# Expert items of 96 slots in fp32 on column halves and quarters, fed by 2 MB units

## The diff under test

Items have 96 slots. The first 64 are a stationary block that is loaded on two halves of the array's columns, each half streaming half of the weight columns; the other 32 are loaded on four quarters, each streaming a quarter. All of it is in fp32, and the high and low parts of weights, tokens and hidden values are gone, with the work of ACT, DVE and POOL on them. The hidden layer goes in chunks of 1024 columns (the last has 512). The units are 2 MB in a ring of seven, which takes the place of the ring and of the buffers for the parts. An expert can have up to three items.

```
-    MSPLIT = 3
-    SLOTS = P
+    MUNIT = 4096
+    SLOTS = 96
+    CHUNKS = [(c, min(1024, FF - c)) for c in range(0, FF, 1024)]
...
             link(ts(it_n[:, 0], ps[0:1, 2], float(SLOTS), 1.0, ALU.is_gt, ALU.add))
+            link(stt(out=it_n[:, 0], in0=ps[0:1, 2], scalar=float(2 * SLOTS), in1=it_n[:, 0], op0=ALU.is_gt, op1=ALU.add))
...
-                    wait_lo(sp, i, j - MRING)
-                    if order[j] == ("w2", 0, 0):
-                        sp.sem_inc(sem("m_turn"), 1)
+                    sp.wait_ge(sem("m_unit"), NU * i + (j - MRING + 1))
+                    sp.sem_inc(sem("m_turn"), 1)
                 sp.dma_start(moe_slot(j), src.rearrange("(k p) n -> p k n", p=P)) \
...
-                for b, kind in ((0, "w1"), (2, "w3")):
-                    for part in range(2):
-                        j = place[kind, g, part]
-                        wait_lo(pe, i, j)
-                        wh, wl = moe_split(j)
-                        three(bank[b + g % 2][:], [((XGH[:, 4 * part + k, :], XGL[:, 4 * part + k, :]),
-                                                    (wh[:, k, :], wl[:, k, :])) for k in range(4)],
-                              part == 0, part == 1).then_inc(sem("m_unit"), 1)
+            def tiled(b, n, xa, xb, w, first, last):
+                for h in range(2):
+                    mm(bank[b][64 * h:64 * h + 64, 0:n // 2], xa, w[:, n // 2 * h:n // 2 * (h + 1)], start=first, stop=last)
+                for q in range(4):
+                    ins = mm(bank[b + 1][blk(q), 0:n // 4], xb, w[:, n // 4 * q:n // 4 * (q + 1)], start=first, stop=last)
+                return ins
...
+            def hidden(i, kind, s):
+                pe.wait_ge(sem("m_s" if kind == "w1" else "m_g"), NC * i + s + 1)
+                k = 0
+                for u in units_of(kind, s):
+                    wait_slot(i, place[u])
+                    for r in range(unit_rows(u)):
+                        ins = tiled(0 if kind == "w1" else 2, CHUNKS[s][1], XG[:, k, 0:NS_A], XG[:, k, NS_A:SLOTS],
+                                    moe_slot(place[u])[:, r], k == 0, k == KD - 1)
+                        k += 1
+                    ins.then_inc(sem("m_unit"), 1)
...
             def item(i, more):
                 pe.wait_ge(sem("m_xg"), 2 * i + 2)
-                for s in range(NGM + 2):
-                    if s < NGM:
-                        hidden(i, s)
+                for s in range(NC):
+                    hidden(i, "w1", s)
+                    if s:
+                        turn(i, s - 1)
+                    else:
+                        scatter(i, 0)
+                    hidden(i, "w3", s)
...
+                    if s:
+                        down(i, s - 1)
+                turn(i, NC - 1)
+                if more:
+                    gather(i + 1)
+                down(i, NC - 1)
...
             nc.gpsimd.iota(io_i, [[1, P]], base=0, channel_multiplier=0).then_inc(sem("iota"), 1)
-            moe_pool(pool)
```

More of the change, by code:

```diff
@@ L44, in hybrid_kernel @@
     MRING = 7
-    MSPLIT = 3
-    SLOTS = P
-    NITEM = NE + TL * 2 // SLOTS
+    MUNIT = 4096
+    SLOTS = 96
+    CHUNKS = [(c, min(1024, FF - c)) for c in range(0, FF, 1024)]
     BIG = 1.0e6
@@ L367, in tmp_k @@
             return tmp[:, j % 2]
-        NI = NE + 3
-        NGM = FF // 512
+        NI = NE + TL * 2 // SLOTS
+        NC = len(CHUNKS)
         rw = sb("rw", [P, KD, NE])
@@ L393, in hybrid_kernel @@
         gate = table(2, NE)
-        rank = table(2, 2, NE)
+        rank = table(3, 2, NE)
         io_i = table(P).bitcast(i32)
         io = table(P)
+        io_slot = table(2 * P)
         it_n = table(4, NE)[0:1]
@@ L403, in hybrid_kernel @@
         OUTT = area(o_mix, 2, D)
[L404 to L418, removed]
-        order = []
-        for s in range(NGM + 2):
-            if s < NGM:
-                order += [("w1", s, 0), ("w1", s, 1), ("w3", s, 0), ("w3", s, 1)]
-            if s >= 2:
-                order += [("w2", s - 2, 0), ("w2", s - 2, 1)]
+        NS_A, NS_B = 64, 32
+        GSM = area(o_m, 768)
@@ new lines, in hybrid_kernel, with unit_rows, units_of @@
+        SGM = area(o_m + 768, 768)
+        GT = area(o_m + 1536, 6, P)
+        YS = area(o_m + 2304, 768)
+        XG = area(o_m + 3072, KD, SLOTS)
+        SEL = area(o_m + 3840, 2, 2 * P)
+        SG = area(o_m + 4352, 2, 2 * P)
+        SGT = area(o_m + 4864, 2 * TL)
+        assert o_ring + MRING * MUNIT <= o_m and table_at[0] <= o_ln, (table_at, o_ln)
+        def unit_rows(u):
+            kind, s, _ = u
+            return MUNIT // (D if kind == "w2" else CHUNKS[s][1])
+        def units_of(kind, s):
+            n = (CHUNKS[s][1] if kind == "w2" else D) // P // unit_rows((kind, s, 0))
+            return [(kind, s, part) for part in range(n)]
@@ L426, in hybrid_kernel @@
+        order = []
+        for s in range(NC):
+            order += units_of("w1", s) + units_of("w3", s)
+            if s:
+                order += units_of("w2", s - 1)
+        order += units_of("w2", NC - 1)
         NU = len(order)
-        assert NU % MRING == 0 and NU % MSPLIT == 0
+        assert NU % MRING == 0
         TURNS = NU // MRING
         place = {u: j for j, u in enumerate(order)}
-        turned = {place["w3", g + 1, 1]: g for g in range(NGM - 1)}
-        turned[place["w2", NGM - 3, 1]] = NGM - 1
@@ L435, in hybrid_kernel @@
         used = [len(range(r, len(units), RING)) if r < RING else 0 for r in range(MRING)]
-        NS = len(splits)
-        def moe_slot(j):
[L439 to L494, removed]
+        def spans(b, s):
+            n = CHUNKS[s][1]
+            if n == 1024:
+                return [(ps[:, b:b + 2, :].rearrange("p b n -> p (b n)")[:, 0:768], slice(0, 768))]
+            return [(bank[b][:, 0:n // 2], slice(0, n // 2)), (bank[b + 1][:, 0:n // 4], slice(n // 2, n // 2 + n // 4))]
@@ L496, in moe_sp, with turned @@
+        def turned(b, s):
+            n = CHUNKS[s][1] // 512 * 3
+            return ps[:, b:b + 2, :].rearrange("p b (f n) -> p (b f) n", n=P)[:, 0:n], n
+        def moe_slot(j):
+            return area(o_ring + (j % MRING) * MUNIT, MUNIT).rearrange("p (k n) -> p k n", k=unit_rows(order[j]))
         def moe_sp(sp):
             def load(e, i, j):
-                kind, g, part = order[j]
+                kind, s, part = order[j]
+                r0, n = P * unit_rows(order[j]) * part, P * unit_rows(order[j])
@@ L499, in load @@
                 if kind == "w2":
-                    r0 = 512 * g + 256 * part
-                    src = moe_w2[0][bass.ds(e, 1)][0, r0:r0 + 256, :] if e is not None else moe_w2[0, 0, r0:r0 + 256, :]
-                else:
-                    w = moe_w1 if kind == "w1" else moe_w3
-                    rows, cols = slice(512 * part, 512 * part + 512), slice(512 * g, 512 * g + 512)
-                    src = w[0][bass.ds(e, 1)][0, rows, cols] if e is not None else w[0, 0, rows, cols]
+                    w, rows, cols = moe_w2, slice(CHUNKS[s][0] + r0, CHUNKS[s][0] + r0 + n), slice(0, D)
+                else:
+                    w, rows, cols = moe_w1 if kind == "w1" else moe_w3, slice(r0, r0 + n), \
+                        slice(CHUNKS[s][0], CHUNKS[s][0] + CHUNKS[s][1])
@@ L506, in load @@
+                src = w[0][bass.ds(e, 1)][0, rows, cols] if e is not None else w[0, 0, rows, cols]
                 if i is not None:
-                    wait_lo(sp, i, j - MRING)
-                    if order[j] == ("w2", 0, 0):
-                        sp.sem_inc(sem("m_turn"), 1)
+                    sp.wait_ge(sem("m_unit"), NU * i + (j - MRING + 1))
+                    sp.sem_inc(sem("m_turn"), 1)
                 sp.dma_start(moe_slot(j), src.rearrange("(k p) n -> p k n", p=P)) \
@@ L530, in moe_act @@
         def moe_act(act, ln_act):
-            for j in range(MSPLIT):
-                moe_hi(act, None, j)
             for t in range(2):
@@ L542, in gather @@
                     act.wait_ge(sem("m_ga"), 2 * i + r + 1)
-                    act.activation(XGH[:, 4 * r:4 * r + 4, :], pk((7, 1)[r], 4, P), ACT.Copy).then_inc(sem("m_xh"), 1)
-            def item(i, more):
[L546 to L552, removed]
-                        act.wait_ge(sem("m_sgT"), i + 1 + 1)
[L554 to L560, removed]
@@ new lines, in gather, with gate_rows @@
+                    act.activation(XG[:, 4 * r:4 * r + 4, :], pk(r, 4, SLOTS), ACT.Copy).then_inc(sem("m_xg"), 1)
+            def gate_rows(i, s):
+                act.wait_ge(sem("m_tr"), NC * i + s + 1)
+                src, n = turned(4, s)
+                act.activation(GT[:, 0:n], src, ACT.Copy).then_inc(sem("m_gt"), 1)
+            def item(i, more):
+                for s in range(NC):
+                    act.wait_ge(sem("m_unit"), NU * i + place[units_of("w1", s)[-1]] + 1)
+                    act.wait_ge(sem("m_g"), NC * i + s + 1)
+                    for src, cols in spans(0, s):
```

(212 more changed lines are left out.)

## The program it belongs to

```
def swiglu(x, w1, w3, w2):
    return (jax.nn.silu(x @ w1) * (x @ w3)) @ w2

def moe_ffn(x, w_router, b_router, w1, w3, w2):     # x 256 x 1024
    logits = (x @ w_router + b_router).astype(jnp.float32)
    top_v, top_i = lax.top_k(logits, TOP_K)         # 2 of 8
    top_w = jax.nn.softmax(top_v, axis=-1)
    gate = jnp.sum(jax.nn.one_hot(top_i, N_EXPERTS) * top_w[..., None], axis=-2)
    out = gate[..., 0:1] * swiglu(x, w1[0], w3[0], w2[0])
    for e in range(1, N_EXPERTS):
        out = out + gate[..., e:e + 1] * swiglu(x, w1[e], w3[e], w2[e])
    return out                                      # w1, w3: 1024 x 3584; w2: 3584 x 1024
```

## Baseline

| | |
|---|---|
| median of three runs | 3051.92 us (3050.04 to 3056.1) |
| profiled execution, its own time | 3051.27 us |
| its span in the profile | 3049.5 us |
| busy: PE, PEld, DVE, ACT, POOL | 88%, 70%, 56%, 47%, 47% |
| weight units of the experts | 378 of 1024 KB |
| HBM over the span | 531.28 MB read, 175 GB/s |
| chain that ended last, by engine | PE 51%, POOL 21%, issue 13%, DVE 9%, ACT 4% |

### Profiler output for the unedited kernel

The page is one execution under the profiler, slowest core; times in us unless marked ns, Lnnn a source line. Parts: engine busy times, 40 slices in busy tenths (PEclk is TensorE's granted clock), DMA queues, the critical chain, the costliest instruction groups (busy, mean ns, idle before and its releaser), DMA issues.

```text
span 3049.5 us, 56340 instructions
## 1 busy us (share of the span) xinstructions
PE 2697.7 (88%) x22667; PEld 2132.1 (70%) x22667; DVE 1714.5 (56%) x2111; ACT 1436.2 (47%) x1971; POOL 1435.1 (47%) x697
## 2 busy tenths in 40 slices
PE   5995877877999999796777868999999999999998
PEld 3773666645777778484666657877878777787876
DVE  3027344454222222617334347978889788887886
ACT  2222344333222222343434335776767676777765
POOL 3333011122434334245101035786867868687785
PEclk9997777779999999897777688999999999999999
DMA  6540000021435353130000036999999999899993
GB/s 223 179 145 11 3 3 3 2 84 55 157 119 179 125 173 117 42 104 11 3 3 3 3 135 219 364 327 339 343 325 364 324 345 338 322 367 323 347 344 148
DMA packets 255372, 535.11 MB, mean 175 GB/s; under 512 B 9664, under 2 KB 83664, under 8 KB 250064
## 3 DMA queue, kind: packets, MB, share of 16 engines
q1 hardware_dynamic: 252048, 528.51, 48.7%
q10 hardware_dynamic: 3136, 3.85, 0.4%
HBM read 531.28 MB, written 1.05 MB: 175 GB/s over the span
## 4 chain that ended last, share of the span: by engine, by line
PE 51%; POOL 21%; issue 13%; DVE 9%; ACT 4%; DMA 1%; ACTq 0%; POOLq 0%; DVEq 0%; SPq 0%
POOL unit_lo L466 20%; PE bank L317 11%; PE bank L319 10%; PE bank L318 10%; PE bank L1802 2%; PE bank L1746 2%; DVE arena L1415 2%; PE bank L1759 2%; PE bank L1715 1%; PE bank L1610 1%; PE bank L1736 1%; PE bank L1778 1%; POOL w_lo L307 1%; PE bank L1786 1%; PE bank L1819 1%
## 5 line engine op out<-in xcount | busy, mean ns | idle before, releaser
L466 POOL TENSOR_TENSOR unit_lo<-arena,unit_hi 128x512 fp32r<-128x512 f32 x378 | 911.0, 2430 | 298.1 <-ACT unit_hi L454 297.5
L466 DVE TENSOR_TENSOR unit_lo<-arena,unit_hi 128x1536 fp32r<-128x1536 f32 x378 | 815.0, 2168 | 167.9 <-ACT unit_hi L454 167.5
L454 ACT ACTIVATE unit_hi<-arena 128x2048 fp32r<-128x2048 f32 x378 | 723.7, 1917 | 271.3 <-PE bank L319 271.2
L307 POOL TENSOR_TENSOR w_lo<-arena,w_hi 128x2048 fp32r<-128x2048 f32 x78 | 354.6, 4546 | 591.3 <-ACT w_hi L301 591.3
L317 PE MATMUL bank<-h_hi,w_hi 128*128 128x512 f32 (+1 forms) x1008 | 388.7, 386 | 48.6 <-DVE h_lo L1263 41.3
L317 PE MATMUL bank<-unit_hi,x_hi 128*128 128x512 f32 x1008 | 398.9, 396 | 13.6 <-POOL unit_lo L466 7.1
L319 PE MATMUL bank<-unit_hi,x_lo 128*128 128x512 f32 x1008 | 394.0, 391 | 0.0
L318 PE MATMUL bank<-unit_lo,x_hi 128*128 128x512 f32 x1008 | 393.2, 390 | 0.0
L319 PE MATMUL bank<-h_hi,w_lo 128*128 128x512 f32 (+1 forms) x1008 | 376.7, 374 | 0.0
L318 PE MATMUL bank<-h_lo,w_hi 128*128 128x512 f32 (+1 forms) x1008 | 374.4, 371 | 0.0
L317 PEld LDWEIGHTS bank<-h_hi,w_hi 128*128 128x128 f32 x1008 | 193.5, 192 | 115.1 <-issue 61.2
(11 more groups left out here) (310 smaller groups left out, 3957.1 us busy)
## 6 DMA issues: line engine op xcount, KB each, us to landing
arena<-in_moe_w_dram SPq DMA_DIRECT2D x378, 1024.0 KB, 5.1
arena<-in_w_mod_dram SPq DMA_DIRECT2D x48, 1024.0 KB, 5.0
arena<-in_ffn_w_dram SPq DMA_DIRECT2D x42, 1024.0 KB, 7.1
arena<-in_w_in_dram SPq DMA_DIRECT2D x26, 1024.0 KB, 6.1
arena<-in_w_out_dram SPq DMA_DIRECT2D x8, 1024.0 KB, 9.1
arena<-in_ctx_dram ACTq DMA_DIRECT2D x1, 1024.0 KB, 11.1
arena<-in_x_dram ACTq DMA_DIRECT2D x1, 1024.0 KB, 13.3
arena<-in_w_in_dram SPq DMA_DIRECT2D x2, 512.0 KB, 5.0
```

What stands on the lines that cost most here:

```text
L307: pool.tensor_tensor(lo, slot_view(splits[i][0]), hi, ALU.subtract).then_inc(sem("w_lo"), 1)
L454: act.activation(moe_split(j)[0], moe_slot(j), ACT.Copy).then_inc(sem("w_hi"), 1)
L466: eng.tensor_tensor(MWL[j % MSPLIT][:, cols], raw, MWH[j % MSPLIT][:, cols], ALU.subtract) \
```

## Measured

Change in run time: +5.6%.

The changed kernel takes 3226.0 us (median of four runs) against 3053.45 us: ratio 1.0559, 95% interval 1.0526 to 1.0592. It is slower by about 172 us.

The account below looks back on a forecast made before the run. The prediction took TensorE to bound the expert stage, transfers close behind. Blocks of 116 us and about 9 us of other work made 125 us an item; nine items saving 4.5 us each, 40 us, gave 3010 us, range 2945 to 3150.

Parts of the forecast that it names:

- the price of a block: Expert stage: a 128 x 1024 block of weights was to take 1.5 x 4 x 0.23 = 1.38 us on TensorE.
- the modulation with 40 groups of four quarters in 41.8 us: Modulation, kernel before: groups of four 512-column matmuls, 1.05 us each, taken to show column groups running beside each other.
- The sum: Expert stage, per item: 84 blocks 116 us, plus gather, transposes and scatter about 9 us, 125 us together.
- TensorE bounds the stage, with the transfers close behind: Expert stage before: TensorE busy 126.6 us of 130 at full clock, DMA at 0.94 moving 340 GB/s.
- the floor of 120 us: Expert stage transfers: an item's 44.04 MB at 367 GB/s were to take at least 120 us.
- Relief of ScalarE, VectorE and GpSimd: Removing their weight splitting was to release TensorE now and then; no size of its own given.
- The ways to the other side: Ways to a slower kernel: further items, or column groups that queue; slower had chance 0.44 in all.
- The first rival named: Number of items: experts with 97 to 128 tokens need a second; one costs 125 us, giving 3135 us; no own chance.
- The second, column groups that queue behind each other: Expert stage matmuls: column groups not running side by side, called worse than a further item; no size or own chance.
- the side to which 0.44 had been given: Whole kernel: the changed kernel is slower; chance 0.44, against faster 0.50 and within 0.2% 0.06.
- The clock and the end: Behind the last expert matmul (3018.6 us): the end was to be left as it is.

## Looking back

### Why the prediction was wrong

The forecast was 3010 us with a range of 2945 to 3150 us; the kernel takes 3226.0 us against 3053.45 us.

**The main cause.** Each time TensorE goes over from matmuls on two column halves to matmuls on four column quarters, or back, 0.144 us pass beyond the time that the columns take. The changed kernel does that twice in each of 92 blocks of an item: 184 x 0.144 us = 26.5 us an item, 238 us over nine items. With the matmuls of a 2 MB unit sorted by width, 42 such changes an item are left, and the kernel takes 3048.5 us in place of 3230.3 us, the same work being done. With both groups on halves, and so no such change between them, a block falls from 1.58 to 1.29 us.

**The step that failed: the price of a block.** The prediction took 1.5 x 4 x 0.23 = 1.38 us for a block of 128 x 1024 weights, as if groups of any width followed one another like passes of one kind. Measured is 1.58 us. The streaming itself was put too high: measured are 0.86 us for the halves and 0.43 us for the quarters, 1.29 us together. What is missing is a term for the two changes of width, 0.29 us a block. The row on which the price rested, the modulation with 40 groups of four quarters in 41.8 us, shows that column groups run beside each other. At 1.05 us a group it was already more than the 4 x 0.23 = 0.92 us that the prediction charged for 512 columns. And the trace of the kernel before holds the price that was put at nothing, because nearly every such group (line 1610) stands among matmuls on the whole width of the array (start us, us, what):

```profile
795.09 0.39 PE L318 MATMUL bank<-h_lo,w_hi 128*128 128x512 f32 x1
795.31 0.40 PE L319 MATMUL bank<-h_hi,w_lo 128*128 128x512 f32 x1
795.64 1.07 PE L1610 MATMUL bank<-arena,cs 128*32 128x512 f32 x8
796.63 0.50 PE L317 MATMUL bank<-g_hi,w_hi 128*128 128x512 f32 x1
796.97 0.39 PE L318 MATMUL bank<-g_lo,w_hi 128*128 128x512 f32 x1
```

By their starts, the matmuls on the whole width follow each other at 0.23 us. The one ahead of the group takes 0.33 us, the group 0.99 us where its columns need 0.86 us, and the one behind it 0.34 us: 0.34 us for going to quarters and back, an estimate of 0.17 us for each change.

The Trainium skill has the rule on its page "TensorEngine Tiling (Array Packing)", section "Tiling Modes", Key Properties: a change of the tiling mode, as opposed to the tile, drains TensorE. These traces agree as far as they go: groups of one width follow each other at 0.86 us for 512 columns, each change of width adds 0.144 us, and no stationary block is loaded ahead across it.

**The sum.** The prediction had 116 us of blocks and 9 us of other work, 125 us an item. Measured are 148.3 us: 108.4 us of streaming (76 x 1.29 + 16 x 0.645), 26.5 us of changes of width, and 13.4 us left over for the rest (gather, transposes, scatter, gaps), 4.4 us more than predicted. Against 129.1 us before, 19.2 us too much, nine times.

**TensorE bounds the stage, with the transfers close behind.** The first half was right and is so after the change: TensorE is busy 98 to 100 us of 100 at a granted clock of 1.00. The second half was wrong for the changed kernel: the floor of 120 us, from 367 GB/s with units of 1 MB, was no floor for units of 2 MB. With most of the quarters left out the transfers moved 407 GB/s, 108 us an item. This didn't decide the outcome, since the changed kernel draws about 300 GB/s.

**Relief of ScalarE, VectorE and GpSimd.** It came: VectorE's share fell from 56% to 25% and GpSimd's from 47% to 16%. But their waits had cost TensorE little: it was busy 126.6 us of 130 before.

**The ways to the other side.** The first rival named, a tenth item because an expert has 97 to 128 tokens, didn't come about: 189 units of 21 an item are nine items. The second, column groups that queue behind each other, is near the cause but not it: groups of one width do run together (two halves of 512 columns in 0.86 us, and four passes of 512 columns at 2.4 GHz are 0.853 us), and time is lost only between groups of two widths. So the outcome lay on the side to which 0.44 had been given, by a way that had no price.

**The clock and the end.** In the expert stage the clock didn't fall. Behind it the granted clock fell to 0.53 for six microseconds among matmuls that wait for each other, where it had been 1.00 before the change, and the end took 37.8 us in place of 30.6 us: 7.2 us of a loss of 174.7 us.

### What to carry to other kernels

When a matrix array is cut into column groups, count the changes of width as a term of its own, and sort the matmuls by width as far as the buffers allow: 142 changes an item fewer gave back 182 us here. A row that shows groups running side by side prices only that pattern. What a change of width costs stands in the starts of the instructions ahead of such a group and behind it; where no trace has both widths, measure one block of both. And a transfer rate read while another engine sets the pace is a lower bound of what the transfers can do, not a floor for the time.

### What the runs showed of the hardware that was not expected

- A change between column halves and column quarters costs about 0.144 us, whatever the length of the groups: 1.01 us in place of 0.86 us for 512 columns, 0.57 us in place of 0.43 us for 256, 0.36 us in place of 0.21 us for 128. Going from the whole width to quarters and back cost 0.34 us in the kernel before.
- Between groups of one width the next stationary blocks are loaded 0.22 us ahead of their matmul; at a change of width the loads begin only together with it.
- Without a change of width, fp32 matmuls on column groups run at their streaming time: 1.29 us a block against 1.28 us at four passes and 2.4 GHz, though each matmul has its stationary block loaded anew.
- With 2 MB units the transfers of one core reached 407 GB/s over 800 us, with most of the matmuls on quarters left out, where 367 GB/s had been the most over an 80 us stretch of the kernel before. Whether that is due to the larger units, to their longer rows (4 KB in w1 and w3 in place of 2 KB) or to less other traffic in the stage wasn't tried.
